# 126 moves in the order of the steps of the first block's scan, on a five-engine kernel with one written order

## The chip, the cores and the metric

The kernel runs on one core of a Trainium2 chip. The metric is device time in microseconds (us) of one execution. Before the change the median of three runs is 1972.53 us (1971.71 to 1975.39). One execution was also taken by the hardware profiler; times inside the kernel are of that one.

## The reference, cut to what matters

The model is two blocks, of which only the first is touched. Its token mixer projects 512 latent and 256 context rows and runs a chunked state-space scan in both directions, beside an attention branch:

```python
p_lat = h_lat @ w_in ; p_ctx = h_ctx @ w_in                   # 1024 wide in; 512 and 256 rows
xbc = silu(dwconv_centred(xbc_raw, conv_w, conv_b))           # three taps along the rows
cs = cumsum(dt * -exp(a_log))                                 # per head, in each chunk of 128 rows
states = einsum('bcsgn,bgrcs,bcsgrp->bcgrpn', bc, exp(cs[..., -1:] - cs), xc)
states[z] = sum_c chunk_decay[z, c] * states[c]               # entering states, by recurrence
scores = (cc @ bc^T)[:, :, None] * exp(segsum(la))            # 128 x 128 per head and chunk
y = scores @ xc + (cc * exp(cs)) @ states                     # forward; the same flipped, added
ssd = rmsnorm((y + d_skip * xs) * silu(z), g)
out = (sigmoid(gate) * (ssd @ w_o_ssd) + sigmoid(gate2) * (att @ w_o_att)) @ w_out
```

The heads lie in four groups (g) of eight; there are four latent chunks (c) and two directions (d), and context chunks that give the first state.

## The kernel before

The Python function `order()` makes one list of 1574 steps, such as `('xbc', 2, 3)`. Each of the five engines has its own instruction program, made by walking this one list and issuing the part of each step that is the engine's. Within an engine the instructions run in the order of the list; between engines, semaphores stand where one reads what another made. So the list fixes what each engine does next and nothing else: an engine that comes to an instruction whose input is late stands still, with all behind it.

The list is first merged out of the groups by shares of work (`steps()`), then shaped by a table of moves, AHEAD_OF. The steps of the stretch in question, about 57 to 518 us of the run:

- `xbc g i` and `z m`: products with h on PE (lines 1002, 1003, 1013), 8 k-steps of three fp32r passes (high by high, low by high, high by low). Weights come in blocks of 128x1024: a DMA issued by SP into one of four raw buffers, a cast to the high half on ACT (line 1576), and the low half by subtraction on POOL (lines 3068, 3069) two blocks ahead of use.
- `taps`, `conv`: the convolution's three taps, one on ACT and two on DVE (2163, 2166), then its silu (DVE 2461).
- `xt`, `bt`: transposes on PE (1332, 1341), copied out by ACT (1703, 1710).
- `xw g d n`: rows scaled by their decay on DVE (2214), into a ring of four buffers.
- `state g d n`: a PE product (1349) into PSUM bank 3 or 4; DVE stores it (2474 for n = 0) or adds it to the decayed state before (2480). That decay is done on ACT for d = 0 (1724, eight instructions) and on POOL for d = 1 (3131).
- `load`: SP brings cumulative sums into the buffer ec (3303); `cap` clips them (DVE 2496), `decay` takes the exponential (ACT 1733, eight instructions), `cb` is the PE product C B (1357), `cbm` its mask (DVE 2490), `cscale` scales C (DVE 2502), `scale` weighs the scores (DVE 2508).
- `out g c`: the output products of a chunk (PE 1372, reading ec and st); `keep` adds the skip (DVE 2516).
- `zgate`, `zsum`: the silu of z, its product and the sum of squares (ACT 1740, 1745; DVE 2204, 2527, 2533, 2536).
- `tm`, `k`, `q`, `gate`: the attention's products (lines 1103, 1104, 1110) and the first gate product.

PSUM banks are rings: 0, 1, 2 and 7 for the products, 3 and 4 for the transposes and states, 5 for `out`, 6 for `cb`; `xbc 1 2` uses banks 3 and 4 by exception. The order of the weight blocks, and with it that of the DMAs and the splits, follows the order of the steps that read them.

```python
self.order = order()
for s in plan.order:
    k = s[0]
```

Of the kernel before, what the change touches and what calls it, by code (L numbers as in the profile page):

```python
# [407 lines left out]
]  # L408


def order():
    o = steps()
    for step, other in AHEAD_OF:
        o.remove(step)
        o.insert(o.index(other), step)
    i = o.index(("state", 0, 1, 1)) + 1
    for s in AMID_FIRST_STATES:
        if s in o:
            o.remove(s)
    o[i:i] = AMID_FIRST_STATES  # L420
    for step in (("xbc", 1, 2), ("xbc", 1, 3), ("xbc", 1, 4), ("xbc", 1, 5)):
        o.remove(step)
    o.insert(o.index(("out", 0, 0)), ("xbc", 1, 2))
    o.insert(o.index(("conv", 1, 0)) + 1, ("xbc", 1, 3))
    o.insert(o.index(("conv", 1, 1)) + 1, ("xbc", 1, 4))
    o.insert(o.index(("load", 4)) + 1, ("xbc", 1, 5))
    for n in range(4):
        o.remove(("z", n))
    for step, other in (("z", 3), ("xw", 1, 0, 2)), (("z", 2), ("xw", 1, 0, 1)), (("z", 0), ("out", 0, 3)), (("z", 1), ("out", 0, 3)):
        o.insert(o.index(other), step)  # L430
    for step in (("taps", 1, 4), ("conv", 1, 4), ("taps", 1, 5), ("conv", 1, 5)):
        o.remove(step)
        o.insert(o.index(("out", 0, 3)), step)
    for x in ("taps", "conv"):
        a, b = o.index((x, 1, 2)), o.index((x, 1, 3))
        o[a], o[b] = o[b], o[a]
    return o


# [149 lines left out]
class Plan:  # L589


    def __init__(self):
        self.order = order()
        self.blocks, self.first, self.upto, self.pair, self.loads = [], {}, [], [], []
        i = 0
# [2951 lines left out]
```

## Time and profile before

| | |
|---|---|
| median of 3 runs | 1972.53 us |
| profiled execution's span | 1970.0 us |
| PE busy, share of the span | 1925.6 us, 98% |
| DVE, ACT, POOL busy | 1198.0, 923.5, 945.3 us |
| granted TensorE clock | full in all 40 slices |

The profiled execution's own time is its span, 1970.0 us: no time outside of the span is recorded for it. That is 2.5 us below the median of the runs. "Busy" is the share of time in which the engine executed something, and the idle time of an engine counts only where the next thing to end waits for it. With PE at 98%, the views to read are those of PE's short gaps: a timeline row of PE carries in brackets how long the engine was idle before it and who released it.

### The profile page before, as it was taken

To read this page: it belongs to the slowest core of one execution; us is meant where nothing else is said; L and a number is where in the kernel's file an instruction comes from. 1 tells how busy PE (TensorE), PEld (TensorE's weight loads), DVE (VectorE), ACT (ScalarE), POOL (GpSimd) and SP (SyncE) were. 2 spreads that over 40 slices of the span, in tenths; PEclk is the share of its full clock that TensorE was granted. 3 is DMA by queue.
4 is the path that set the end of the run, shared out by engine and by line. 5 is a ranking of instruction groups with operands and counts; after the bars stand their busy time and mean duration, and the time that the engine had idled before them with its cause. 6 is when DMAs were issued, how large, how long until landed. Compare 5 with 4: busy or idle time off the path is not lost.

```text
span 1970.0 us, 28999 instructions
## 1 busy us (share of the span) xinstructions
PE 1925.6 (98%) x11395; PEld 1595.0 (81%) x11395; DVE 1198.0 (61%) x1932; ACT 923.5 (47%) x1747; POOL 945.3 (48%) x702
## 2 busy tenths in 40 slices
PE   6999999999999999999999999999999999999998
PEld 5878787888788878888888888888688777889986
DVE  6587979694566646664544440345765575876664
ACT  4555756564455544233434342344655454534442
POOL 1343323234534226564444444454474561788883
PEclk9999999999999999999999999999999999999999
DMA  8256353543321117664332334335122323233333
GB/s 310 76 168 191 110 182 117 182 145 105 107 62 55 43 56 285 226 227 158 96 107 86 107 85 148 99 115 187 55 74 81 82 55 115 85 98 97 89 121 138
DMA packets 92327, 242.48 MB, mean 123 GB/s; under 512 B 28192, under 2 KB 31392, under 8 KB 90784
## 3 DMA queue, kind: packets, MB, share of 16 engines
q1 hardware_dynamic: 89312, 232.24, 37.3%
q10 hardware_dynamic: 2880, 8.39, 1.1%
q8 instruction: 90, 1.47, 0.3%
q14 instruction: 45, 0.37, 0.1%
HBM read 223.14 MB, written 14.29 MB: 121 GB/s over the span
## 4 chain that ended last, share of the span: by engine, by line
PE 89%; DVE 3%; POOL 3%; ACT 2%; DMA 1%; issue 1%; SPq 0%; ACTq 0%; DVEq 0%
PE ps L1002 21%; PE ps L1003 20%; PE ps L1013 20%; PE ps L1372 3%; PE ps L1447 2%; PE ps L1434 2%; PE ps L1038 1%; PE ps L1037 1%; PE ps L1422 1%; PE ps L1349 1%; PE ps L1048 1%; PE ps L1509 1%; PE ps L1103 1%; PE ps L1110 1%; PE ps L1104 1%; POOL wlo L3069 1%
## 5 line engine op out<-in xcount | busy, mean ns | idle before, releaser
L3068 POOL TENSOR_TENSOR wlo<-raww,whi 128x512 fp32r<-128x512 f32 x217 | 303.6, 1399 | 668.3 <-ACT whi L1576 667.8
L1576 ACT CAST whi<-raww 128x1024 fp32r<-128x1024 f32 (+2 forms) x299 | 295.4, 995 | 197.3 <-PE ps L1013 134.4
L3069 POOL TENSOR_TENSOR wlo<-raww,whi 128x512 fp32r<-128x512 f32 x217 | 309.7, 1427 | 0.0
L1002 PE MATMUL ps<-hT_h,whi 128*128 128x512 f32 (+1 forms) x688 | 251.3, 374 | 2.4 <-DVE st L2480 1.7
L1003 PE MATMUL ps<-hT_l,whi 128*128 128x512 f32 (+1 forms) x688 | 244.6, 365 | 0.0
L1013 PE MATMUL ps<-hT_h,wlo 128*128 128x512 f32 (+1 forms) x688 | 152.4, 364 | 0.0
L1002 PEld LDWEIGHTS ps<-hT_h,whi 128*128 128x128 f32 x688 | 129.8, 189 | 27.3 <-issue 3.4
L1003 PEld LDWEIGHTS ps<-hT_l,whi 128*128 128x128 f32 x688 | 129.9, 189 | 21.9 <-issue 1.7
L1013 PEld LDWEIGHTS ps<-hT_h,wlo 128*128 128x128 f32 x688 | 119.2, 189 | 20.7 <-issue 0.5
L1002 PE MATMUL ps<-h_h,whi 128*128 128x512 f32 x336 | 130.7, 389 | 0.0
L1003 PE MATMUL ps<-h_l,whi 128*128 128x512 f32 x336 | 130.7, 389 | 0.0
L1002 PE MATMUL ps<-H_h,whi 128*128 128x512 f32 x320 | 127.2, 398 | 0.6 <-DVE sq L2204 0.4
L1003 PE MATMUL ps<-H_l,whi 128*128 128x512 f32 x320 | 124.8, 390 | 0.0
L3072 POOL TENSOR_TENSOR wlo<-raww,whi 128x768 fp32r<-128x768 f32 (+2 forms) x47 | 85.3, 1821 | 41.2 <-ACT whi L1576 41.1
L2163 DVE SCALAR_TENSOR_TENSOR ua<-ps,vc,ua 128x511 f32<-128x511 f32 x44 | 33.0, 750 | 107.1 <-ACT ua L1604 107.1
L1733 ACT ACTIVATE ec<-ec,la 128x128 f32<-128x128 f32 x256 | 77.6, 389 | 30.0 <-DVE ec L2496 30.0
L1013 PE MATMUL ps<-h_h,wlo 128*128 128x512 f32 x336 | 83.0, 389 | 0.0
L1013 PE MATMUL ps<-H_h,wlo 128*128 128x512 f32 x320 | 79.0, 389 | 0.0
L2189 DVE TENSOR_REDUCE small<-ps 128x1 f32<-128x513 f32 (+1 forms) x64 | 48.2, 754 | 46.9 <-PE ps L1427 38.5
L1611 ACT ACTIVATE Pm<-ps,small 128x513 f32<-128x513 f32 (+1 forms) x64 | 47.6, 745 | 57.6 <-DVE small L2189 57.3
L1003 PEld LDWEIGHTS ps<-h_l,whi 128*128 128x128 f32 x336 | 63.1, 188 | 13.1
L1013 PEld LDWEIGHTS ps<-h_h,wlo 128*128 128x128 f32 x336 | 63.1, 188 | 13.1
(642 smaller groups left out, 4863.8 us busy)
## 6 DMA issues: line engine op xcount, KB each, us to landing
ec<-csd SPq DMA_DIRECT2D x32, 1024.0 KB, 8.2
raww<-in_w_up SPq DMA_DIRECT2D x44, 512.0 KB, 3.6
modr<-in_w_mod SPq DMA_DIRECT2D x32, 512.0 KB, 5.9
raww<-in_w_xbc SPq DMA_DIRECT2D x24, 512.0 KB, 3.8
raww<-in_w_gl SPq DMA_DIRECT2D x24, 512.0 KB, 3.9
raww<-in_w_z SPq DMA_DIRECT2D x16, 512.0 KB, 3.6
raww<-in_w_g SPq DMA_DIRECT2D x16, 512.0 KB, 3.6
raww<-in_w_os SPq DMA_DIRECT2D x16, 512.0 KB, 4.0
```

The costliest lines, as they stand in the source:

```text
L1002: e.matmul(o, whi[:, i, c], hi(k)[:, t0:t1], start=(k == 0), stop=False)
L1003: e.matmul(o, whi[:, i, c], lo(k)[:, t0:t1], start=False, stop=False)
L1013: last = e.matmul(o, wlo[:, i, c], hi(k)[:, t0:t1], start=False, stop=(k == kt - 1))
L1372: last = e.matmul(o, x(slice((r + half) * 64, (r + half) * 64 + 64)), w[:, r + half, :], start=(i == 0), stop=(i == 3))
L1434: last = e.transpose(ps[:, b, j * 128:(j + 1) * 128], Pm[:, (i % 2) * 4 + j, 1 + kb * 128:1 + (kb + 1) * 128], ident)
L1576: e.copy(o, x.rearrange("p (k c) -> p k c", c=64) if p == plan.first["dt", 0] else x).then_inc(*w_high.mark(("high", p)))
L1611: e.activation(dst, S, ACT.Exp, bias=sm[:, 1:2], accum_out=sm[:, 2:3]).then_inc(*a_func.mark(event, *drained))
L1733: last = e.activation(E[:, r, :], E[:, r, :], ACT.Exp, bias=la[:, c, h:h + 1])
L2189: e.tensor_reduce(sm[:, 1:2], S, AXX, ALU.max, negate=True).then_inc(*v_step.mark(event))
L3068: e.tensor_tensor(o[:, 0:512], x[:, 0:512], h[:, 0:512].bitcast(F32), ALU.subtract).then_inc(*p_wlow.mark(("first half", p)))
L3069: e.tensor_tensor(o[:, 512:1024], x[:, 512:1024], h[:, 512:1024].bitcast(F32), ALU.subtract).then_inc(*p_wlow.mark(("split", p), ("raw fre ...
L3072: e.tensor_tensor(o, x, h.bitcast(F32), ALU.subtract).then_inc(*p_wlow.mark(("first half", p), ("split", p), ("raw free", p)))
```

## The change

A new table, LAST_MOVES, is applied at the end of `order()`: for each pair, the first step is taken out of the list and put directly ahead of the second. There are 126 pairs. The list has the same 1574 steps after it, and the steps at positions 59 to 518 stand in another order. No instruction is added or taken away, and nothing else in the kernel is changed. (Line numbers in the changed kernel are 48 higher behind the table, 51 higher behind the loop.)

```diff
+LAST_MOVES = [
+    (('gate', 0), ('qout', 1)), (('zgate', 15), ('rope',)), (('zsum', 13), ('z', 15)), (('load', 17), ('zsum', 12)),
...
+    (('dt', 0), ('dt', 1)),
+]
...
+    for step, other in LAST_MOVES:
+        o.remove(step)
+        o.insert(o.index(other), step)
     return o
```

Three places are shown as instructions. The first is DVE in group 0, behind the last of the `cap` steps of chunk 0. Before (st is a state's sum, cbm the mask, the line 2502 is cscale, 2508 scale, the line 2163 begins `taps 1 0`):

```order
L2480 TENSOR_TENSOR st<-stt__97,ps 128x512
L2496 TENSOR_TENSOR ec<-ec,csm 128x1024
L2490 TENSOR_TENSOR cbm<-ps,cst 128x128 x2
L2502 TENSOR_TENSOR ec<-ec,CTs_86 128x1024
L2480 TENSOR_TENSOR st<-stt__97,ps 128x512 x2
L2502 TENSOR_TENSOR ec<-ec,CTs_86 128x1024
L2508 TENSOR_TENSOR ec<-ec,cbm 128x1024 x2
L2163 SCALAR_TENSOR_TENSOR xsl_83<-ps,vc,xsl_83 128x511
```

And after:

```order
L2531 TENSOR_TENSOR st<-stt__97,ps 128x512 x2
L2547 TENSOR_TENSOR ec<-ec,csm 128x1024
L2541 TENSOR_TENSOR cbm<-ps,cst 128x128 x2
L2531 TENSOR_TENSOR st<-stt__97,ps 128x512 x2
L2553 TENSOR_TENSOR ec<-ec,CTs_86 128x1024
L2559 TENSOR_TENSOR ec<-ec,cbm 128x1024
L2547 TENSOR_TENSOR ec<-ec,csm 128x1024
L2553 TENSOR_TENSOR ec<-ec,CTs_86 128x1024
L2559 TENSOR_TENSOR ec<-ec,cbm 128x1024
L2214 SCALAR_TENSOR_TENSOR xsl_83<-ps,vc,xsl_83 128x511
```

The last two state sums of the group moved ahead of the first `cscale`, and a `cap` of the next chunk (`cap 0 1 0`) moved ahead of the second `cscale` and `scale`.

The second is PE in group 1, where the product `z 3` ends (its last row is the eight by wlo) and `xbc 2 0` begins. Before (rows with xw and xwc are states, the row with CTs_87 is `cb 1`):

```order
L1013 MATMUL ps<-hT_h,wlo 128x512 x8
L1349 MATMUL ps<-xwc,Btok 128x512 x2
L1349 MATMUL ps<-xw,Btok 128x512 x2
L1349 MATMUL ps<-xwc,Btok 128x512
L1357 MATMUL ps<-CTs_87,BTs_85 128x128 x4
L1349 MATMUL ps<-xwc,Btok 128x512
L1002 MATMUL ps<-hT_h,whi 128x512
```

And after:

```order
L1064 MATMUL ps<-hT_h,wlo 128x512 x8
L1400 MATMUL ps<-xw,Btok 128x512
L1400 MATMUL ps<-xwc,Btok 128x512 x2
L1400 MATMUL ps<-xw,Btok 128x512 x2
L1408 MATMUL ps<-CTs_87,BTs_85 128x128 x4
L1400 MATMUL ps<-xwc,Btok 128x512 x2
L1053 MATMUL ps<-hT_h,whi 128x512
```

Seven states now stand behind `z 3` where six stood: `state 1 1 1` was moved behind that product.

The third is DVE in group 3, from the `cscale` pair of chunk 1 on (2496 is cap, 2508 scale, 2516 keep). Before:

```order
L2502 TENSOR_TENSOR ec<-ec,CTs_87 128x1024 x2
L2496 TENSOR_TENSOR ec<-ec,csm 128x1024
L2508 TENSOR_TENSOR ec<-ec,cbm 128x1024 x2
L2516 SCALAR_TENSOR_TENSOR yg<-xsl_83,vc,ps 128x128 x4
L2496 TENSOR_TENSOR ec<-ec,csm 128x1024 x2
```

And after:

```order
L2553 TENSOR_TENSOR ec<-ec,CTs_87 128x1024 x2
L2547 TENSOR_TENSOR ec<-ec,csm 128x1024
L2567 SCALAR_TENSOR_TENSOR yg<-xsl_83,vc,ps 128x128 x4
L2559 TENSOR_TENSOR ec<-ec,cbm 128x1024
L2547 TENSOR_TENSOR ec<-ec,csm 128x1024
L2559 TENSOR_TENSOR ec<-ec,cbm 128x1024
L2547 TENSOR_TENSOR ec<-ec,csm 128x1024
```

`keep 3 0` moved ahead of both `scale` steps of chunk 1, and `cap 3 2 0` in between them.

## Rows read from the trace of the kernel before

**Rows 1.** The page: span, busy time by engine, chain that ended last.
```profile
span 1970.0 us, 28999 instructions
PE 1925.6 (98%) x11395; PEld 1595.0 (81%) x11395; DVE 1198.0 (61%) x1932; ACT 923.5 (47%) x1747; POOL 945.3 (48%) x702
PE 89%; DVE 3%; POOL 3%; ACT 2%; DMA 1%; issue 1%; SPq 0%; ACTq 0%; DVEq 0%
```
**Rows 2.** Waits of PE, 60 to 520 us: us in total, times, longest.
```profile
PE ps L1002 <- DVE st L2480: 1.7, 1, 1.7
...
PE ps L1372 <- DVE ec L2508: 0.8, 1, 0.8
```
**Rows 3.** Timeline, 124 to 131 us: start, us, what [idle before <-releaser].
```profile
127.23 0.47 PE L1002 MATMUL ps<-hT_h,whi 128*128 128x512 f32 x1 [1.71 <-DVE st L2480]
...
124.27 1.66 DVE L2502 TENSOR_TENSOR ec<-ec,CTs 128x1024 f32<-128x1024 f32 x1
125.86 1.27 DVE L2480 TENSOR_TENSOR st<-stt__97,ps 128x512 f32<-128x512 f32 x2
...
128.19 4.55 DVE L2508 TENSOR_TENSOR ec<-ec,cbm 128x1024 f32<-128x1024 f32 x2
...
127.44 1.98 POOL L3068 TENSOR_TENSOR wlo<-raww,whi 128x512 fp32r<-128x512 f32 x1 [2.59 <-ACT whi L1576]
129.38 2.27 POOL L3069 TENSOR_TENSOR wlo<-raww,whi 128x512 fp32r<-128x512 f32 x1
```
**Rows 4.** Timeline, 135 to 149 us, PE and DVE.
```profile
135.75 0.66 PE L1372 MATMUL ps<-ec,xtok 128*64 128x128 f32 x8
147.97 0.66 PE L1372 MATMUL ps<-ec,xtok 128*64 128x128 f32 x8
...
143.04 2.35 DVE L2508 TENSOR_TENSOR ec<-ec,cbm 128x1024 f32<-128x1024 f32 x2
145.31 0.73 DVE L2163 SCALAR_TENSOR_TENSOR xsl<-ps,vc,xsl 128x511 f32<-128x511 f32 x1
...
147.66 0.68 DVE L2461 SCALAR_TENSOR_TENSOR xsl<-sq,xsl 128x512 f32<-128x512 f32 x1
```
**Rows 5.** Timeline of PE, 184 to 189 us.
```profile
185.49 1.05 PE L1341 MATMUL ps<-cst,BTs 128*128 128x128 f32 x6 [0.33 <-ACT xtok L1703]
```
**Rows 6.** Timeline, 203 to 212 us, PE, DVE and POOL.
```profile
203.95 1.88 PE L1349 MATMUL ps<-xwc,Btok 128*128 128x512 f32 x4
...
209.33 1.13 PE L1349 MATMUL ps<-xwc,Btok 128*128 128x512 f32 x2 [0.86 <-DVE st L2480]
...
211.65 0.79 PE L1002 MATMUL ps<-hT_h,whi 128*128 128x512 f32 x1
...
208.60 0.68 DVE L2480 TENSOR_TENSOR st<-stt__97,ps 128x512 f32<-128x512 f32 x1
...
206.71 1.42 POOL L3131 TENSOR_TENSOR stt__97<-st,etot 128x512 f32<-128x512 f32 x1 [2.91 <-DVE st L2480]
```
**Rows 7.** Timeline of PE, 307 to 311 us.
```profile
307.94 2.39 PE L1349 MATMUL ps<-xw,Btok 128*128 128x512 f32 x4
```
**Rows 8.** Timeline of PE, 408 to 421 us.
```profile
408.25 1.10 PE L1349 MATMUL ps<-xwc,Btok 128*128 128x512 f32 x2 [1.22 <-DVE xwc L2214]
...
420.23 0.66 PE L1372 MATMUL ps<-ec,xtok 128*64 128x128 f32 x8 [0.76 <-DVE ec L2508]
```
**Rows 9.** DVE in one window: us, busy (instructions), granted clock, DMA share, GB/s.
```profile
404.00:420.00 16.00, 15.65 (x22) 1.00 0.26 84
```
**Rows 10.** Timeline, 425 to 433 us, DVE, PE and POOL.
```profile
429.24 1.23 DVE L2508 TENSOR_TENSOR ec<-ec,cbm 128x1024 f32<-128x1024 f32 x1 [1.39 <-ACT ec L1733]
...
432.69 0.66 PE L1372 MATMUL ps<-ec,xtok 128*64 128x128 f32 x8
...
431.58 2.25 POOL L3069 TENSOR_TENSOR wlo<-raww,whi 128x512 fp32r<-128x512 f32 x1
```
**Rows 11.** SP's loads of ec issued at 424.0 and 424.4 us: issue to landing.
```profile
DMA to landing us min/median/max: 5.8/7.6/9.5
```

More of the change, by code:

```diff
@@ L408 @@
 ]
+LAST_MOVES = [
+    (('gate', 0), ('qout', 1)), (('zgate', 15), ('rope',)), (('zsum', 13), ('z', 15)), (('load', 17), ('zsum', 12)),
+    (('out', 3, 3), ('keep', 3, 2)), (('z', 12), ('tmout', 'w_v', 0, 5)), (('k', 9), ('z', 12)),
+    (('scale', 3, 3, 1), ('k', 9)), (('scale', 3, 3, 0), ('cscale', 3, 3, 1)), (('cbm', 3, 3), ('tm', 'w_v', 0, 5)),
+    (('keep', 3, 1), ('cbm', 3, 3)), (('tm', 'w_v', 0, 3), ('tmout', 'w_v', 0, 3)),
+    (('cap', 3, 2, 1), ('decay', 3, 2, 0)), (('load', 16), ('cap', 3, 2, 1)), (('out', 3, 1), ('load', 16)),
+    (('cap', 3, 2, 0), ('scale', 3, 1, 1)), (('load', 15), ('cap', 3, 2, 0)), (('keep', 3, 0), ('scale', 3, 1, 0)),
+    (('tmout', 'w_v', 0, 0), ('cbm', 3, 1)), (('out', 3, 0), ('load', 14)), (('scale', 3, 0, 0), ('cscale', 3, 0, 1)),
+    (('kout', 8), ('cbm', 3, 0)), (('cscale', 3, 0, 0), ('cap', 3, 0, 1)), (('zsum', 10), ('xw', 3, 1, 4)),
+    (('xw', 3, 1, 3), ('z', 11)), (('zgate', 10), ('xw', 3, 1, 3)), (('zsum', 8), ('zgate', 9)),
+    (('xw', 3, 0, 4), ('state', 3, 0, 1)), (('z', 10), ('zgate', 8)), (('state', 3, 0, 0), ('state', 3, 1, 0)),
+    (('xw', 3, 0, 2), ('state', 3, 0, 0)), (('keep', 2, 3), ('xt', 3, 1)), (('z', 9), ('xt', 3, 0)),
+    (('load', 13), ('xt', 3, 4)), (('scale', 2, 3, 1), ('taps', 3, 4)), (('xbc', 3, 5), ('scale', 2, 3, 0)),
+    (('load', 12), ('cscale', 2, 3, 1)), (('cbm', 2, 3), ('decay', 2, 3, 1)), (('cap', 2, 3, 1), ('decay', 2, 3, 0)),
+    (('cap', 2, 2, 1), ('taps', 3, 2)), (('keep', 2, 1), ('xbc', 3, 3)), (('load', 11), ('xbc', 3, 2)),
+    (('cscale', 2, 1, 0), ('cbm', 2, 1)), (('taps', 3, 0), ('xbc', 3, 1)), (('cscale', 2, 0, 0), ('decay', 2, 0, 1)),
+    (('zsum', 7), ('state', 2, 1, 4)), (('cap', 2, 0, 1), ('zsum', 7)), (('cap', 2, 0, 0), ('cap', 2, 0, 1)),
+    (('zsum', 5), ('state', 2, 0, 4)), (('cb', 2), ('zgate', 6)), (('cbm', 2, 0), ('cb', 2)),
+    (('xw', 2, 1, 4), ('state', 2, 0, 3)), (('xw', 2, 1, 3), ('zsum', 4)), (('xw', 2, 1, 2), ('z', 6)),
+    (('state', 2, 1, 0), ('xw', 2, 1, 1)), (('load', 9), ('xt', 2, 3)), (('xw', 2, 0, 0), ('load', 9)),
+    (('z', 5), ('xw', 2, 0, 0)), (('taps', 2, 5), ('conv', 2, 4)), (('scale', 1, 3, 0), ('cscale', 1, 3, 1)),
+    (('z', 4), ('scale', 1, 3, 0)), (('out', 1, 2), ('cbm', 1, 3)), (('cap', 1, 3, 1), ('conv', 2, 3)),
+    (('cap', 1, 3, 0), ('cap', 1, 3, 1)), (('taps', 2, 3), ('xbc', 2, 4)), (('conv', 2, 2), ('keep', 1, 1)),
+    (('load', 8), ('scale', 1, 2, 0)), (('cbm', 1, 2), ('decay', 1, 2, 1)), (('cscale', 1, 2, 0), ('cap', 1, 2, 1)),
+    (('xbc', 2, 3), ('decay', 1, 2, 0)), (('conv', 2, 1), ('cap', 1, 2, 0)),
+    (('scale', 1, 1, 0), ('cscale', 1, 1, 1)), (('load', 6), ('cap', 1, 1, 1)), (('cap', 1, 1, 0), ('conv', 2, 0)),
+    (('cscale', 1, 0, 0), ('decay', 1, 0, 1)), (('cap', 1, 0, 1), ('decay', 1, 0, 0)), (('xbc', 2, 0), ('zsum', 3)),
+    (('state', 1, 1, 4), ('xbc', 2, 0)), (('cap', 1, 0, 0), ('state', 1, 1, 4)), (('state', 1, 0, 4), ('zgate', 3)),
+    (('cb', 1), ('state', 1, 0, 4)), (('state', 1, 0, 3), ('xw', 1, 1, 3)), (('state', 1, 1, 1), ('state', 1, 0, 2)),
+    (('zsum', 0), ('state', 1, 1, 1)), (('xw', 1, 1, 1), ('xw', 1, 0, 2)), (('zgate', 1), ('state', 1, 0, 1)),
+    (('z', 2), ('state', 1, 1, 0)), (('zgate', 0), ('z', 2)), (('xt', 1, 0), ('bt', 1)),
+    (('xt', 1, 4), ('out', 0, 3)), (('load', 5), ('xt', 1, 4)), (('taps', 1, 5), ('conv', 1, 4)),
+    (('taps', 1, 4), ('z', 1)), (('scale', 0, 3, 0), ('taps', 1, 2)), (('load', 4), ('scale', 0, 3, 0)),
+    (('cbm', 0, 3), ('load', 4)), (('out', 0, 2), ('conv', 1, 3)), (('decay', 0, 2, 1), ('cscale', 0, 2, 1)),
+    (('scale', 0, 2, 0), ('decay', 0, 2, 1)), (('keep', 0, 1), ('scale', 0, 2, 0)), (('cap', 0, 2, 1), ('xbc', 1, 4)),
+    (('cap', 0, 2, 0), ('cap', 0, 2, 1)), (('out', 0, 1), ('cscale', 0, 1, 1)), (('scale', 0, 1, 0), ('out', 0, 1)),
+    (('decay', 0, 1, 1), ('scale', 0, 1, 0)), (('load', 3), ('cbm', 0, 1)), (('cap', 0, 1, 1), ('decay', 0, 1, 0)),
+    (('taps', 1, 1), ('conv', 1, 0)), (('xbc', 1, 2), ('scale', 0, 0, 1)), (('load', 2), ('cscale', 0, 0, 1)),
+    (('cap', 0, 1, 0), ('load', 2)), (('scale', 0, 0, 0), ('cap', 0, 1, 0)),
+    (('cscale', 0, 0, 0), ('scale', 0, 0, 0)), (('decay', 0, 0, 0), ('state', 0, 1, 3)),
+    (('xw', 0, 1, 4), ('xbc low', 1, 1)), (('xw', 0, 0, 4), ('state', 0, 1, 2)),
+    (('cap', 0, 0, 0), ('state', 0, 0, 2)), (('xw', 0, 1, 3), ('cap', 0, 0, 0)), (('cb', 0), ('state', 0, 1, 1)),
+    (('xw', 0, 1, 2), ('state', 0, 0, 1)), (('xw', 0, 1, 0), ('bt', 0)), (('xw', 0, 0, 0), ('xw', 0, 1, 0)),
+    (('load', 0), ('conv', 0, 5)), (('xbc', 0, 5), ('taps', 0, 5)), (('dt', 2), ('xbc', 0, 2)),
+    (('dt', 0), ('dt', 1)),
+]
```

## The prediction, made before the changed kernel was run

> **What bounds the kernel now.** I read the page first: PE is busy 1925.6 of 1970.0 us and carries 89% of the chain that ended last [rows 1]. No instruction is added or removed, so the change can only act through PE's gaps in its own stretch. The second view is therefore PE's waits there. The longest are 1.7 us for a state's sum on DVE, 1.2 for the scaled rows xwc, and 0.8 for a `scale` ahead of an output product [rows 2, 8]; each of them happens once. The third view is the timeline at each wait, which shows who was late and by how much. What a reader should see: these three add up to 3.7 us, and with the smaller ones at the edges of each group the whole that a perfect order could give back is some 6 us, 0.3% of the span.
>
> Everything below is worked out in the profiled execution, whose own time is its span of 1970.0 us, 2.5 us under the median of the runs. A change of this kernel under 0.2%, 3.9 us, can't be told from none.
>
> **The change, place by place** (minus is faster).
>
> *Group 0, `xbc 1 2`.* This product uses banks 3 and 4, so PE must wait until the last two states are summed: idle 1.71 us until 127.23, while DVE did `cscale 0 0 0` from 124.27, then the two sums from 125.86 to 127.13 [rows 3]. After, both sums stand ahead of that `cscale`, and DVE does `xw 0 1 3` and `cap 0 0 0` in earlier idle time. I place the second sum's end at 126.2: a `cscale` taken away (1.66) would give 125.5, but PE ends the last state only there, and the sums follow one by one. So PE starts 0.9 earlier. Then the price. `taps 1 1` (four rows of DVE) and `cap 0 1 0` now run ahead of things they ran behind. In the old trace the taps rows took from 145.31 to 147.66, 2.35 us, behind `scale 0 1 1`, which ended at 145.39 (143.04 and 2.35); `out 0 1` began at 147.97 [rows 4]. After, the same 2.35 stand ahead of that `scale`, so it is ready at 145.39 + 2.35 = 147.7, or 147.9 with `cap 0 1 0`'s small change to the queue, while PE would now want it at 147.97 - 0.9 = 147.1. `out 0 1` waits 0.8 and the gain is gone. The first `out` of the group, at 135.75 before and 134.85 after, is covered: its `scale 0 0 1` moves from 132.74 (128.19 and 4.55) by one `cap`, about 1.2, and by the 0.3 by which the longer run of 4.55 may shift, to some 134.2. Net 0, from -0.9 (the taps turn out hidden) to +1.2 (the cover of 0.65 gone too, see the rival).
>
> *Group 1, transposes.* `xt 1 4` now goes ahead of `out 0 3`, so its copy on ACT is finished while PE does the output; before, PE stood 0.33 us for such a copy [rows 5], and twice 0.2 further on. I take -0.3; -0.65 at best, 0 at worst.
>
> *Group 1, states.* Each sum needs the decayed state before it, and the banks are two, so a state may go to PE only when the one two ahead is summed. Before, PE waited 0.86 at 209.33 for the sum of 208.60, itself behind a decay on POOL of 1.42 [rows 6], and 0.5 once more. After, `state 1 1 1` is on the far side of `z 3`. PE leaves `z 3` 0.87 us earlier, at 203.1, but with four links of the reverse chain ahead of it where three were: state 0.87 (four rows, two states, take 1.80 to the next row and 1.88 in all), sum 0.69, then twice decay 1.42 and sum 0.69 with about 0.2 of semaphore on each side, in all 203.1 + 0.87 + 0.69 + 2 x 2.5 = 209.65; DVE has a sum of squares and a gate product of about 1.4 us between them; then `state 1 1 4`, 0.87. That makes 211.95 for `xbc 2 0` against 211.65 before [rows 6]. The place is counted from PE's arrival, which the transposes bring 0.3 forward: 211.95 - 211.35 = 0.6, and I write +0.55, since DVE's arrival may move with it a little. The bounds: 0 if DVE's insertions fall in gaps, +1.5 if POOL's decay waits behind a weight split of 1.3 to 2.
>
> *Group 2.* The transposes behind `z 4` and `z 5` wait less: four gaps of under 0.2 us each, I take -0.15, at most -0.35, at worst +0.5 (they now come sooner behind the convolution). At the end of the states, four rows that need 1.75 took 2.39 [rows 7]; `cb 2` now stands between them and gives the sum 0.8 us to end: -0.35, between -0.6 and 0.
>
> *Group 3.* PE waited 1.22 at 408.25 for xwc, and again 0.76 at 420.23 for the `scale` of `out 3 0` [rows 8]. The moves put `zsum 10` (0.6 on DVE) ahead of `xw 3 1 4`, so the first of these grows by +0.65. But the second ends last on DVE, which was busy 15.65 of the 16 us from 404 to 420 [rows 9] and has the same work in that time after: `out 3 0` starts at 420.1 either way, and what went into the first wait comes out of the second. Net 0, from -0.8 (DVE's idle time before 404 used) to +0.8.
>
> *Group 3, chunk 2.* `cap 3 2 0` waits for its load and now stands ahead of `scale 3 1 1`, on which `out 3 1` waits. The loads were issued at 424.0; the first landed 5.8 us later [rows 11], at 429.8. The `cap` then ends at 430.9 and the `scale` at 432.1, where before it ended at 430.47 (429.24 and 1.23). `out 3 1` started at 432.69 [rows 10]. Alone this is hidden with 0.4 to spare, so the cost is between 0 and +0.8; I take +0.3, because POOL is splitting at that time.
>
> Here a row and a rule are weighed. Beside POOL, two `scale` steps took 4.55 us instead of 2.35, and POOL's two splits 1.98 and 2.27 [rows 3, 4]. A later split beside one `cap` took 2.25 as well [rows 10]. The Trainium skill (SBUF — State Buffer, Who interferes with whom) says that a DVE instruction with two SBUF inputs contends with a GpSimd one that reads SBUF, for whole instructions, and that who issues first decides. The rows agree: 1.98 + 2.27 and 4.55 overlap almost wholly, as turns taken would. By the rule the `cap` and `scale` of this place would each let a split of 1.3 pass and `out 3 1` would be late by 0.8, which makes the sum +0.6 rather than +0.1.
>
> *The end of the stretch.* `gate 0` goes ahead of `qout 1`; the swap of the second q is issued later behind SP's weight load, but its cast on ACT comes after gate work in any case, with about 1.2 us left. `z 9`, `z 12`, the loads and the splits moved with them are all many microseconds ahead of use: 0. The moves at the front (`dt 0`, `dt 2`, `xt 0 4`) trade one gap of 0.3 for another: 0.
>
> **Sum.** 0 - 0.3 + 0.55 - 0.15 - 0.35 + 0 + 0.3 + 0 = +0.05 us: 1970.05 in the profile's terms, 1972.6 as a median. The waits change place and stay.
>
> **Rivals.**
>
> 1. *The waits go and are not given back.* Then 0.9 (`xbc 1 2`), 0.65 (transposes of group 1), 1.3 (its states), 0.35 and 0.5 (group 2), 1.2 and 0.8 (group 3): 5.7 us, 1966.8. For it: DVE has 39% of idle time over the span [rows 1], and nearly all of PE's waits are for DVE, which the new order feeds earlier. Against it: in groups 0 and 3 the same steps that leave one wait stand ahead of the next `scale`.
>
> 2. *The other side: more of DVE's steps ahead of an output fall beside POOL's splits.* The place is DVE's `scale` ahead of `out 0 0`, `out 0 1`, `out 3 0` and `out 3 1`. The price is what rows 3 and 4 differ by, 4.55 - 2.35 = 2.2 us for a pair. It decides as soon as `scale` is less than 2.2 us ahead of PE, and after the change I have 0.65, -0.8, -0.8 and 0.4. The four lose 1.55, 2.2, 2.2 and 0.8 against my sum if all meet a split: 6.7, though `out 0 0`'s loss then covers most of `out 0 1`'s, so 5.0, or 1977.6. For it: the two rows of 3. Against it: a split takes some 4 us even so (1.98 and 2.27), and one output follows the other by 12.2 us (135.75 to 147.97), so that all four meet one is unlikely.
>
> 3. *Most moves do nothing.* A move past steps of other engines changes no engine's order, so only a few tens of the 126 touch anything PE waits for, and those waits stay too: 1972.5. It gives the same time as the forecast, by another way.
>
> **How the numbers follow.** The forecast 0.52, rival 1 0.23, rival 2 0.13, rival 3 0.12. The forecast's own range is -2.5 to +3: 1970 to 1975.5; rival 1 gives part of its sum more often than all, so half of it lies between 1968.6 and 1967. The range of 8 in 10 is 1967.5 to 1976. Faster by over 3.9 us: most of rival 1, and the lower tail, 0.23. Slower by as much: rival 2's upper part, 0.11. Within: 0.66. The likeliest is 1972.5.
>
> **What would show it.** In the new profile: (a) the wait of `xbc 1 2` for line 2531 falls from 1.71 to about 0.8, and `out 0 1` shows a wait for line 2559 of about 0.8; if that isn't there, rival 1 gains. (b) A wait of 0.5 to 1 us inside the seven states behind `z 3`, with `xbc 2 0` at 211.5 to 212. (c) `out 3 0` at 420 whatever stands before. (d) `out 3 1` waiting 0 to 0.8. (e) If `scale` rows of over 2 us stand ahead of several outputs that wait for them, rival 2 is right. I'm wrong if PE's busy time changes, if the difference arises behind 520 us, or if two or more of the old waits are gone with nothing new.

## The result, and the profile after

The changed kernel takes 1977.2 us (median of 20 runs, 1974.84 to 1981.92) against 1972.67 (20 runs, 1971.41 to 1975.4). The ratio is 1.0022, 95% interval 1.0016 to 1.0028: slower by 0.2%, outside of the range that was given. The profiled execution has a span of 1973.5 us, 3.5 more than before.

The page after, with the lines that answer to [rows 1]; PE's busy time has not grown:

```profile
span 1973.5 us, 28995 instructions
PE 1924.4 (98%) x11395; PEld 1595.5 (81%) x11395; DVE 1208.2 (61%) x1932; ACT 922.7 (47%) x1747; POOL 954.5 (48%) x702
PE 87%; DVE 5%; POOL 3%; ACT 2%; DMA 1%; issue 1%; SPq 0%; ACTq 0%; DVEq 0%
```

DVE is busy 10.2 us longer and POOL 9.2 with the same instructions. The chain that ended last goes through DVE for 5% of the span, not 3%. PE's waits from 60 to 525 us, to be held against [rows 2] (us in total, times, longest):

```profile
PE ps L1423 <- DVE ec L2559: 3.0, 3, 1.5
PE ps L1400 <- DVE xw L2265: 2.4, 1, 2.4
PE ps L1400 <- DVE xwc L2265: 1.9, 1, 1.9
PE ps L1053 <- DVE st L2531: 0.8, 1, 0.8
```

The wait that was cut is the last line: 0.8, where [rows 2] have 1.7. The first three are what came in its place: 3.0 where PE waited 0.8 for a `scale` before, one wait of 2.4 in group 1 where there were two of 0.50 and 0.86, and 1.9 for xwc where it was 1.2. Where the time goes is seen by the start of each output product against the same start before (PE's rows of ec in the timeline; executions differ at the start of the run by up to 0.7 us, two of those below by 0.9 and 2.1, so what counts is the step from one to the next):

| start of | before | after | difference | step |
|---|---|---|---|---|
| out 0 0 | 135.75 | 134.76 | -0.99 | -0.99 |
| out 0 1 | 147.97 | 148.55 | +0.58 | +1.57 |
| out 0 3 | 180.42 | 181.44 | +1.02 | +0.44 (xt 1 4 now ahead of it) |
| out 1 0 | 228.83 | 229.72 | +0.89 | -0.13 |
| out 2 0 | 327.83 | 328.54 | +0.71 | -0.18 |
| out 3 0 | 420.23 | 421.95 | +1.72 | +1.01 |
| out 3 1 | 432.69 | 435.63 | +2.94 | +1.22 |

The difference stays at 2.9 up to 560 us; the last 0.6 arises behind, where PE waits 0.9 instead of 0.3 for one row of DVE (qp_l) in a part that wasn't changed. Timeline of PE after, at 126, 148, 209, 410 and 435 us. The first row holds the gain, the others the new waits:

```profile
126.25 0.47 PE L1053 MATMUL ps<-hT_h,whi 128*128 128x512 f32 x1 [0.83 <-DVE st L2531]
...
148.55 0.66 PE L1423 MATMUL ps<-ec,xtok 128*64 128x128 f32 x8 [1.50 <-DVE ec L2559]
...
209.41 1.10 PE L1400 MATMUL ps<-xw,Btok 128*128 128x512 f32 x2 [2.41 <-DVE xw L2265]
...
410.39 1.10 PE L1400 MATMUL ps<-xwc,Btok 128*128 128x512 f32 x2 [1.92 <-DVE xwc L2265]
...
435.63 0.66 PE L1423 MATMUL ps<-ec,xtok 128*64 128x128 f32 x8 [1.15 <-DVE ec L2559]
```

The first started 0.98 earlier than in [rows 3]. Then DVE after, from there up to the `scale` for which 148.55 waited:

```profile
126.07 1.22 DVE L2553 TENSOR_TENSOR ec<-ec,CTs 128x1024 f32<-128x1024 f32 x1
127.20 1.22 DVE L2559 TENSOR_TENSOR ec<-ec,cbm 128x1024 f32<-128x1024 f32 x1
128.34 2.32 DVE L2547 TENSOR_TENSOR ec<-ec,csm 128x1024 f32<-128x1024 f32 x1
130.58 2.31 DVE L2553 TENSOR_TENSOR ec<-ec,CTs 128x1024 f32<-128x1024 f32 x1
...
136.29 0.74 DVE L2214 SCALAR_TENSOR_TENSOR xsl<-ps,vc,xsl 128x511 f32<-128x511 f32 x1
...
139.66 1.52 DVE L2512 SCALAR_TENSOR_TENSOR xsc__88<-sq,xsc__88 128x256 f32<-128x256 f32 x1
...
147.07 1.22 DVE L2559 TENSOR_TENSOR ec<-ec,cbm 128x1024 f32<-128x1024 f32 x1
```

DVE has no idle time of note in these 20 us. Two rows of 1.2 take 2.3, and one of 0.42 takes 1.52, each beside a split of POOL. Before, the splits cost DVE nearly as much in this stretch, only on other rows: the `scale` pair of 4.55 in [rows 3], and this pair of `cap`, which takes 2.35 elsewhere:

```profile
135.98 3.44 DVE L2496 TENSOR_TENSOR ec<-ec,csm 128x1024 f32<-128x1024 f32 x2
```

`scale 0 1 1` ends at 148.29; PE wanted it at 147.05 and starts at 148.55.

### The profile page after: what moved, and what is told of

Read it like the earlier page. It is cut to its first block, busy times and chain, and to the rows that moved or that the text cites. A ratio compares the mean times of both kernels' runs of the same rounds, so it can differ in the third digit from the quotient of the medians.

```text
span 1973.5 us, 28995 instructions
## 1 busy us (share of the span) xinstructions
PE 1924.4 (98%) x11395; PEld 1595.5 (81%) x11395; DVE 1208.2 (61%) x1932; ACT 922.7 (47%) x1747; POOL 954.5 (48%) x702
## 4 chain that ended last, share of the span: by engine, by line
PE 87%; DVE 5%; POOL 3%; ACT 2%; DMA 1%; issue 1%; SPq 0%; ACTq 0%; DVEq 0%
PE ps L1053 20%; PE ps L1054 20%; PE ps L1064 19%; PE ps L1423 3%; PE ps L1498 2%; PE ps L1485 2%; PE ps L1400 1%; PE ps L1089 1%; PE ps L1088 1%; PE ps L1473 1%; PE ps L1099 1%; PE ps L1560 1%; PE ps L1154 1%; POOL wlo L3120 1%; PE ps L1057 1%
## 5 line engine op out<-in xcount | busy, mean ns | idle before, releaser
L3119 POOL TENSOR_TENSOR wlo<-raww,whi 128x512 fp32r<-128x512 f32 x217 | 311.9, 1437 | 663.2 <-ACT whi L1627 662.7
L3120 POOL TENSOR_TENSOR wlo<-raww,whi 128x512 fp32r<-128x512 f32 x217 | 312.5, 1440 | 0.0
```

What stands on the lines that cost most here:

```text
L3119: e.tensor_tensor(o[:, 0:512], x[:, 0:512], h[:, 0:512].bitcast(F32), ALU.subtract).then_inc(*p_wlow.mark(("first half", p)))
L3120: e.tensor_tensor(o[:, 512:1024], x[:, 512:1024], h[:, 512:1024].bitcast(F32), ALU.subtract).then_inc(*p_wlow.mark(("split", p), ("raw fre ...
```

## The experiments

Each time below is the median of 8 to 12 runs, held against the median of the kernel before in the same batch (21 to 35 runs); a pair in brackets is the 95% interval of the ratio. A "step" is that of the table above, out of the one profiled execution.

A spell of low clock, below, is a stretch in which the granted TensorE clock is 0.50, the lower of its two levels (1.2 GHz). Each one seen inside the profiles lasted 3.4 us and cost about 1.7 us (in the step to out 1 0, +1.57 in e3 with one and -0.13 after without). One more begins in the last 2 to 5 us of every profile, in the kernel before too, and is not counted here. The runs agree with spells of this size: those of the kernel before lie near 1971.5, 1973.0 and 1975.0, with a mean granted clock of 0.999, 0.998 and 0.997, and 1.7 us are 0.0009 of the span.

**Which group costs.** Parts of the table alone:

```diff
-    for step, other in LAST_MOVES:
+    for step, other in LAST_MOVES[91:]:     # e1, group 0; e2, from group 3 on: LAST_MOVES[:33]
```

> Only the moves of group 0 (positions 59 to 177) are applied. Theory A (three separate places cost the time: out 0 1, the states of group 3, out 3 1): the product xbc 1 2 starts about 1.0 us earlier than before, out 0 1 starts about 0.6 later (148.55 against 147.97), everything behind keeps +0.6, span +0.6 (1970.6). Theory B (the loss is one of alignment, and arises anywhere once the order is disturbed): the span differs by something else, above all behind 180 us, by more than 1 us.

Measured: 1973.33 us (11 runs) against 1973.14; ratio 1.000 (0.9991 to 1.0008). The step at out 0 1 is +1.55 and nothing is added behind it up to the end of group 3: theory A. The span, 1972.0 and not 1970.6, has a spell at 1298 in it.

> Only the moves from group 3 on (positions 391 to 518). Theory A: out 3 0 starts 1.0 us later than before and out 3 1 2.2 later, span +2.2 to +2.9 (1972.2 to 1972.9). Theory B or the rival that group 3 suffers only because it starts 0.7 us late after the earlier groups: under +1.0.

Measured: 1976.79 against 1973.14, 1.002 (1.0012 to 1.0029). The steps are +1.01 at out 3 0 and +2.37 at out 3 1, where one wait of 2.3 stands. Group 3 alone makes the kernel about as slow as all the moves do. The wait is twice that of the changed kernel (1.15), with the same order in this group. The rows show why: here POOL's split began ahead of the `cap`, there behind it. DVE and POOL in e2 (the changed kernel's rows stand further below, with the account of out 3 1):

```profile
431.77 2.17 DVE L2547 TENSOR_TENSOR ec<-ec,csm 128x1024 f32<-128x1024 f32 x1 [1.53 <-DMA ec<-csd]
433.86 2.29 DVE L2559 TENSOR_TENSOR ec<-ec,cbm 128x1024 f32<-128x1024 f32 x1
```

```profile
431.57 1.29 POOL L3119 TENSOR_TENSOR wlo<-raww,whi 128x512 fp32r<-128x512 f32 x1 [6.85 <-ACT whi L1627]
```

POOL was first by 0.20, took its usual 1.29, and both of DVE's rows took 2.2 to 2.3 instead of 1.2. A few tenths in the load's landing or in POOL's start thus decide between a wait of 1.1 and one of 2.3. The span, 1976.1, lay above the 1972.2 to 1972.9 that were expected: 1.1 are this wait, 1.7 a spell at 1303, and 1.1 a longer wait at 939 (1.74 instead of 0.59).

**Single places put back**, in the changed kernel:

```diff
+    o.remove(('cap', 3, 2, 0))
+    o.insert(o.index(('scale', 3, 1, 1)) + 1, ('cap', 3, 2, 0))          # e3
...
+    o.remove(('taps', 1, 1))
+    o.insert(o.index(('conv', 1, 1)), ('taps', 1, 1))                    # e4
```

> All 126 moves, but cap 3 2 0 again behind scale 3 1 1. In the changed kernel's trace scale 3 1 1 ended at 435.38, out 3 1 was wanted at 434.5 and waited 1.15. Theory A: the scale no longer stands behind the cap, is done by 431.7, the wait is gone, out 3 1 starts 1.15 earlier and the span falls by 1.15 (1972.3). Rival: the wait moves to the cap or decay ahead of out 3 2, and the span falls by less than 0.4.

Measured: 1976.53 against 1973.14, 1.0013 (1.0005 to 1.0022). Out 3 1 comes without a wait, step 0.00 instead of 1.22. Its profiled execution shows a spell of low clock directly behind the long wait of group 1, which hides the gain in its span (1974.8).

> All 126 moves, but taps 1 1 again behind out 0 1. In the changed kernel scale 0 1 1 was ready at 148.29 and out 0 1 waited 1.5. Without the 2.35 us of the four taps rows ahead of it: ready by 146.0, no wait, out 0 1 starts at 147.0, 1.0 earlier than in the kernel before, and 1.5 earlier than with all moves; span 1972.0. Rival: the taps rows, now later, hold up the bank of the product xbc 1 1 and so xbc 1 4, and the gain is given back by out 0 2 (span 1973.5).

Measured: 1974.54 against 1973.14, 1.0011 (1.0002 to 1.0019). The wait of 1.5 at out 0 1 is gone and out 0 1 starts at 146.71; the step is 0.00. PE's timeline there, with no idle time ahead of the row:

```profile
146.71 0.66 PE L1425 MATMUL ps<-ec,xtok 128*64 128x128 f32 x8
```

The rival (a bank held up) did not show: the difference is the same at out 0 2. So `taps 1 1` ahead of the `scale` is what gave the gain of this place back. The median is still above that of before, because the losses of groups 1 and 3 are all in it.

**How much of it is POOL beside DVE.** In both orders POOL's splits of the blocks of `xbc` (from `xbc 1 2` on), `z` and `k` were cut to 2 columns each. The low halves of these weights are then stale, so only the times are of use. Not cut were the blocks of the other products, one of which is split at about 401 and one at about 420, and the states' decays on POOL:

```diff
...
+                        r = 2 if p in thin else 512
-                        e.tensor_tensor(o[:, 0:512], x[:, 0:512], h[:, 0:512].bitcast(F32), ALU.subtract)
+                        e.tensor_tensor(o[:, 0:r], x[:, 0:r], h[:, 0:r].bitcast(F32), ALU.subtract)
```

> The changed order; POOL's two low splits of each block of the products xbc (from 1 2 on), z and k take 2 columns instead of 512 each, so the low halves of these weights are left stale and POOL hardly touches SBUF beside DVE. Theory C (the loss is DVE's steps meeting POOL's splits): out 0 1 and out 3 1 no longer wait (1.5 and 1.15 before); against the same cut in the old order (e6) out 3 1 is under 1.2 us later, not 2.9. Theory D (the order alone is worse): the gap to e6 at out 3 1 stays above 2.2.

> The order before the change with the same cut of POOL's splits. Both theories: the state's wait ahead of xbc 1 2 shrinks by up to 0.6 (a cscale of 1.66 becomes 1.21), the wait of 0.8 for out 3 0 goes to under 0.4, span 0.5 to 2 us under 1970.

Measured: e5 1974.28 against 1973.06 (1.0002, 0.9993 to 1.0011), e6 1972.05 (0.9993, 0.9984 to 1.0002). From out 0 0 to out 3 1 the full change loses 3.93 us against before. With the splits cut it loses 2.50. A spell of low clock at 408 makes up to 1.7 of that: less, if PE would have waited in that time anyway, as it did for 0.36 at out 3 0. So the loss without it is 0.8 at least, and 1.3 if out 3 0 then came as late as in the changed kernel (its step +1.01). The old order with the same cut differs from before by -0.04. PE's waits in e5 (same columns as above):

```profile
PE ps L1400 <- DVE xw L2265: 2.4, 1, 2.4
PE ps L1400 <- DVE xwc L2265: 1.9, 1, 1.9
...
PE ps L1423 <- DVE ec L2559: 0.6, 1, 0.6
```

The waits for the `scale` are 0.6 instead of 3.0, while those for xw and xwc have not moved. Place by place, the cut takes away 1.57 at out 0 1, 0.6 in group 2 and 0.5 at out 3 1 (its step is 0.73 instead of 1.22), 2.7 in all. There theory C holds. Up to out 3 0 the cut took nothing away: the step is +2.26, and e9 below, uncut and with a spell in the same place, has +2.27. It couldn't, since the rows of DVE that are slow in this stretch stand beside the split at 401 and the decays, which were not cut.

So e5 doesn't tell POOL from the order there; the rows do. From 397.10 before and 397.85 after up to the end of the `scale` for out 3 0, DVE has the same 30 rows in both kernels, in another order. DVE over this stretch, before and after (us, busy (instructions); the 31st is a row that overlaps the end by 0.1):

```profile
397.10:420.02 22.92, 21.14 (x94) 14.95 (x92) 22.37 (x31) 17.53 (x51) 7.85 (x6) 1.00 0.21 70
397.84:421.74 23.90, 21.31 (x94) 14.95 (x92) 23.23 (x31) 18.21 (x53) 6.91 (x6) 1.00 0.19 67
```

The columns are PE, PEld, DVE, ACT and POOL. The stretch starts at the same place, 27.1 to 27.2 us behind out 2 3, and takes 0.98 more, of which 0.86 is DVE being busy for longer with the same rows. The long ones before, then after, then POOL after:

```profile
401.82 1.18 DVE L2536 TENSOR_TENSOR acc<-acc,sq 128x512 f32<-128x512 f32 x1
403.52 1.18 DVE L2214 TENSOR_TENSOR xwc<-xtok,wdec 128x512 f32<-128x512 f32 x1
```

```profile
404.22 1.56 DVE L2578 TENSOR_TENSOR yg<-yg,sq 128x512 f32<-128x512 f32 x1
405.70 1.53 DVE L2265 TENSOR_TENSOR xwc<-xtok,wdec 128x512 f32<-128x512 f32 x1
411.47 1.03 DVE L2578 TENSOR_TENSOR yg<-yg,sq 128x512 f32<-128x512 f32 x1
```

```profile
405.18 1.50 POOL L3182 TENSOR_TENSOR stt__97<-st,etot 128x512 f32<-128x512 f32 x1
410.92 1.04 POOL L3182 TENSOR_TENSOR stt__97<-st,etot 128x512 f32<-128x512 f32 x1 [4.24 <-DVE st L2531]
```

Each of these rows takes 0.7 where POOL is idle. Over the 30 rows the excess over such short rows is 1.46 before and 2.34 after. So this loss too is rows of DVE that fell beside POOL, here beside the decays above all. That is read off the rows of one execution of each order; no run took the decays away.

My expectation for e6 was wrong: the wait for the state's sum stayed at 1.71, that for out 3 0 at 0.8, and its shortest run (1971.18) is that of the kernel before.

**The states of group 1, and the clock.**

> All moves, but xw 1 1 1 and state 1 1 1 ahead of z 3 again. The changed kernel has one wait of 2.4 us at 206.4 (before: 0.5 and 0.86), and in one profiled execution with it the granted clock fell to half for 3.4 us just behind it. Theory E (long waits bring on spells of low clock): with the wait cut in two short ones the time from out 0 3 to out 1 0 changes by only -0.1 to -0.5, but the median falls by 0.8 or more and the runs spread less (highest under 1980). Rival: the median falls by the same 0.1 to 0.5 only.

Measured: 1976.98 against 1973.06, 1.0022 (1.0013 to 1.0031). The edit (`xw 1 1 1` and `state 1 1 1` ahead of `z 3`) didn't touch the wait: it was still 2.4. DVE's rows named the real cause, `state 1 0 3` ahead of `xw 1 1 3`: DVE stood for ACT's decay with the rows queued behind that PE needed. So e9 puts those rows ahead again, and e12 makes this one swap in the kernel before:

```diff
+    o.remove(('state', 1, 0, 3))
+    o.insert(o.index(('xw', 1, 1, 3)), ('state', 1, 0, 3))               # e12, in the kernel before
```

> All moves, but xw 1 1 3 and xw 1 0 4 ahead of state 1 0 3 again. In the changed kernel's trace DVE stood 1.1 us for ACT's decay at 207.98 with these rows queued behind, and PE waited 2.4 for them. Theory E (a long single wait of PE costs itself and then, in about half of the executions, a spell of low clock behind it worth 1.7): the wait at 206.4 falls from 2.8 to at most 1.4 start to start, part of it comes back at the next state; out 1 0 0.3 to 1.0 earlier against out 0 3; no spell at 209; the median falls by more than the profile's difference, 1.0 or more. Rival: the median falls only by what the rows show.

Measured: 1975.67 against 1972.19, 1.0015 (1.0007 to 1.0024). The wait fell to 0.62 and the step from out 0 3 to out 1 0 from -0.13 to -1.36, with no spell there. The median lies 3.5 above before, where the changed kernel's lies 4.5 above.

> The kernel before with a single move: state 1 0 3 ahead of xw 1 1 3. Theory E: the two waits of 0.9 and 1.2 (start to start) at 206 to 208 become one of 2.4 to 3.0, out 1 0 starts 0.2 to 0.9 later, and the median rises by more than that, 0.8 to 2.0, with a spell of low clock at about 209 in some executions. Rival: nothing beyond the 0.2 to 0.9.

Measured: 1973.76 against 1972.19, 1.001 (1.0001 to 1.0019). PE in e12's timeline, and three stretches of it (us, busy time of PE, PEld, DVE, ACT and POOL with instructions, granted clock, DMA share, GB/s):

```profile
209.97 1.10 PE L1351 MATMUL ps<-xw,Btok 128*128 128x512 f32 x2 [2.41 <-DVE xw L2216]
210.91 1.68 PE L1351 MATMUL ps<-xwc,Btok 128*128 128x512 f32 x2
```

```profile
206.00:211.00 5.00, 2.59 (x7) 0.87 (x6) 3.78 (x7) 3.76 (x16) 1.04 (x1) 1.00 0.20 79
211.00:214.60 3.60, 3.60 (x12) 2.48 (x11) 2.66 (x6) 1.89 (x5) 1.04 (x1) 0.53 0.21 77
214.60:220.00 5.40, 5.40 (x24) 4.15 (x23) 4.55 (x8) 2.97 (x5) 0.00 (x0) 1.00 0.22 83
```

And DVE ahead of it:

```profile
208.54 0.69 DVE L2482 TENSOR_TENSOR st<-stt__97,ps 128x512 f32<-128x512 f32 x1 [1.22 <-ACT stt__97 L1726]
209.14 0.69 DVE L2216 TENSOR_TENSOR xw<-xtok,wdec 128x512 f32<-128x512 f32 x1
```

One swap makes one wait of 2.41 out of the two of 0.50 and 0.86, and a second row of states that took 1.02 to 1.1 elsewhere takes 1.68 at the low clock behind it. The step to out 1 0 is +2.49: 1.7 of clock, and 0.8 that the wait adds net.

> The single swap of e12 once more, on another chip or hour. Theory E: again one wait of 2.8 at 206, the median 0.8 to 2.0 above before, and a spell of low clock behind 209 or none in this one profile (half of the profiles with this wait so far had it).

Measured: 1974.29 against 1972.97, 1.0011 (1.0002 to 1.002), with the spell again:

```profile
211.80:215.20 3.40, 3.40 (x8) 1.70 (x7) 1.78 (x4) 2.50 (x7) 1.04 (x1) 0.50 0.03 9
```

Over all 19 profiles: a spell lies directly behind this wait in 6 of the 10 executions that have it (e3, e7, e8, e12, e13, e15) and in none of the 9 that have not. In group 3 a spell lies at 407 to 410 or at 436 to 438 in 4 of 11 executions with the new order there (e5, e9 twice, e10, e14), in none of 8 with the old. The runs say the same beyond the profiles: over the 11 runs of each, the mean granted clock was 0.9979 in e12 and 0.9976 in e15, against 0.9986 and 0.9982 for the kernel before in the same batch. The difference is worth 1.2 to 1.3 us (an estimate, 0.0006 of 1970), which is 0.7 of a spell per execution. Theory E holds for the place. That it is the length of the wait that matters is a strong sign and not shown by itself: another spell stands near 1300 us in 12 of the 19 profiles, where PE has no wait, and a wait of 1.9 at about 1425, which all 19 have, was followed by one in e17 alone.

**Group 3 up to out 3 0.** Three single steps put back in the changed kernel (each is first taken out of the list):

```diff
...
+    o.insert(o.index(('xw', 3, 0, 1)), ('z', 9))                         # e7
+    o.insert(o.index(('xw', 3, 1, 4)) + 1, ('zsum', 10))                 # e10
+    o.insert(o.index(('zgate', 9)), ('xw', 3, 0, 4))                     # e13
```

> All moves, but z 9 behind the transposes of group 3 again. In the changed kernel these transposes end at 389.3 instead of 383.5, and DVE's chain up to the scale of out 3 0 starts late. Theory A: out 3 0 starts 0.7 to 1.0 earlier than with all moves, the wait for xwc (1.9) may stay. Rival (zsum 10 ahead of xw 3 1 4 is the cause): out 3 0 not earlier by more than 0.3.

> All moves, but zsum 10 behind xw 3 1 4 again. Theory as predicted (DVE has the same work before out 3 0): PE's wait at 407.9 falls from 2.28 to about 1.6, and out 3 0 starts as late as with all moves (421.9 less what the start of the run differs). Rival: out 3 0 starts 0.6 earlier too.

> All moves, but xw 3 0 4 behind state 3 1 1 again. In the changed kernel DVE stands 1.9 us before 397.85 for the buffer of that row, with two sums queued behind it, and PE's wait at 398 is 0.9 start to start where it was 0.3. Theory F (the 1.0 us lost up to out 3 0 is DVE's idle time ahead of this row, because DVE's chain sets out 3 0): the wait at 398 falls to 0.3 to 0.5 and out 3 0 starts 0.5 to 1.0 earlier against out 2 3. Rival: DVE's chain loses its time elsewhere, and out 3 0 starts less than 0.3 earlier.

Measured: e7 1977.75 against 1973.06 (1.0026), step at out 3 0 +0.98; e10 1977.01 against 1972.19 (1.0022), step +0.83; e13 1978.01 against 1972.97 (1.003, 1.002 to 1.0041), step +1.98. None of them brings the 1.0 back (0.2 in e10). e10 confirms that out 3 0 waits for DVE: the wait for xwc fell from 1.92 to 1.12, and that of out 3 0 rose from 0.36 to 0.70. e13 refutes theory F: DVE's idle time of 1.9 ahead of 399 stayed (now ahead of a state's sum), PE's wait there went, and one of 2.34 came at 412.7:

```profile
409.26 1.10 PE L1402 MATMUL ps<-xwc,Btok 128*128 128x512 f32 x2 [0.99 <-DVE xwc L2267]
412.70 1.10 PE L1402 MATMUL ps<-xwc,Btok 128*128 128x512 f32 x2 [2.34 <-DVE xwc L2267]
```

> All moves, with five places as before: taps 1 1, xw 1 1 3 and xw 1 0 4, xw 3 0 4, zsum 10, cap 3 2 0. If these places hold the whole loss: no wait at out 0 1 or out 3 1, no single wait over 1.8 but the known ones; span 1969 to 1970.5 without a spell of low clock, median 1971 to 1972.5, as good as the selection in e11. If not (something else in group 3 costs): above 1973.

Measured: 1973.58 against 1972.97, 1.0002 (0.9993 to 1.0011), span 1971.1 with two spells of low clock, one at 407. The waits at out 0 1 and out 3 1 are gone, but the median is above 1973: by the test set beforehand, something else in group 3 costs. It is not seen in PE's step at out 3 0, +1.84, of which the spell makes up to 1.7, because PE came late to this output and did not wait. It is seen on DVE: the `scale` for out 3 0 ends 51.62 us behind the start of out 2 3, where it was 50.05 before and 51.07 after, and the excess of the 30 rows beside POOL is 2.32, as in the changed kernel. So `zsum 10` and `xw 3 0 4` together don't give the 1.0 back either. Two waits of 1.00 and 0.84 stand directly ahead of the spell at 407.

**A version that beats both.** The moves up to group 2 (`LAST_MOVES[33:]`) with the edits of e4 and e9, in e11 and again in e16; and group 0 alone with that of e4, in e17:

> The moves up to group 2 alone, with taps 1 1 behind out 0 1 and xw 1 1 3, xw 1 0 4 ahead of state 1 0 3 as before. Theory A: keeps the 1.0 of xbc 1 2, has none of the waits at out 0 1, of group 3 or of 206; span 1968.5 to 1969.2 without a spell of low clock, median 1.0 to 2.0 under before. Rival: the gain is under 0.5, because another wait takes it.

> The selection of e11 once more, to see whether its gain of 0.1% repeats. If it does: 0.7 to 2.0 us under before in the median. If it was chance: within 0.5.

> The moves of group 0 alone, with taps 1 1 behind out 0 1. Theory A: of e11's gain, the 1.0 us at xbc 1 2 is all of group 0's; span 1969.0 to 1969.4 without a spell of low clock, median 0.6 to 1.4 under before, and 0 to 0.6 over e16. Rival: the median gains nothing, the gain of e11 comes with fewer spells elsewhere.

Measured: e11 1971.06 against 1972.19, 0.999 (0.9982 to 0.9999); e16 1970.88 against 1972.92, 0.9989 (0.998 to 0.9998); e17 1970.47 against 1972.92, 0.9991 (0.9983 to 1.0). The gain is 0.1%, and the interval of e17 reaches 1.0. In e17 every output from out 0 0 on starts 0.97 to 1.00 earlier than before. The selection repeats, and in the median all of its gain is there with group 0 alone, although in the profile the selection gains 0.9 us more between out 0 3 and out 1 0.

## Why the prediction was wrong

The sum said +0.05 and the profile +2.9 in the stretch. What failed is the term for DVE's rows beside POOL, which the sum had at 0.2 us for `scale 0 1 1`, at nothing up to out 3 0, and at part of 0.3 at out 3 1. It measured 0.4 above the forecast, 0.9, and 1.1. The low clock behind the longer waits had no term at all. By its own steps:

- *`xbc 1 2` starts 0.9 earlier*: right, 0.98.
- *`out 0 1` waits 0.8 and the gain is gone, net 0*: the mechanism was right (e4: without `taps 1 1` there is no wait), the size wrong. It waited 1.5, the place cost +0.6 instead of 0. Of the 0.7 that the wait was too short, 0.4 are the `scale`, ready at 148.29 and not at 147.9: the splits at 138 fell beside the convolution's last rows, 1.10 and 1.52 instead of 0.68 and 0.43 (+1.5), where before they fell beside two `cap` (+1.1). The taps rows themselves took their 2.35. The rest is the 0.26 from the end of the `scale` to the start of the product, which I had left out.
- *Transposes and states of group 1, -0.3 + 0.55*: +0.31 against +0.25, and that is luck. `xt 1 4` ahead of `out 0 3` cost 0.44 there, and the rest gave 0.13. I had it as several delays of the reverse chain. It was one wait of 2.4 with another cause (e8, e9), which a look at DVE's order at `state 1 0 3` would have shown, and I had no price for the clock behind it.
- *Group 2, -0.5*: -0.18.
- *Group 3 up to out 3 0, net 0*: this is the step that failed most plainly. Its first half held (the wait for xwc grew from 1.22 to 1.92, forecast +0.65, and out 3 0 is set by DVE, e10). Its second half, "has the same work in that time after", did not. The work was the same 30 rows, but they took 23.9 us instead of 22.9, since other rows fell beside POOL and lost 2.34 instead of 1.46 there. The `scale` ended at 421.74, 1.73 later, of which 0.71 came with the start. DVE busy for 15.65 of 16 us [rows 9] says that it was the bound, not that the same rows take the same time in another order.
- *`out 3 1`, between 0 and +0.8, taken +0.3*: +1.22. I had weighed a rule against it and not taken it. The Trainium skill (SBUF — State Buffer, Who interferes with whom) says that a DVE instruction with two SBUF inputs contends with a GpSimd one that reads SBUF, and that the order of issue decides who waits. The trace agrees with it. DVE and POOL after, at this place:

```profile
431.91 1.23 DVE L2547 TENSOR_TENSOR ec<-ec,csm 128x1024 f32<-128x1024 f32 x1 [1.31 <-DMA ec<-csd]
433.05 2.32 DVE L2559 TENSOR_TENSOR ec<-ec,cbm 128x1024 f32<-128x1024 f32 x1
```

```profile
431.94 2.35 POOL L3119 TENSOR_TENSOR wlo<-raww,whi 128x512 fp32r<-128x512 f32 x1 [6.85 <-ACT whi L1627]
434.25 2.25 POOL L3120 TENSOR_TENSOR wlo<-raww,whi 128x512 fp32r<-128x512 f32 x1
```

POOL began 0.03 behind the `cap` and took 2.35 instead of 1.3; the `scale` then took 2.32 instead of 1.2. Each pays for the other's whole instruction: POOL's row ends 1.15 behind the end of the `cap`, and the `scale` 1.1 behind the end of POOL's row. In e2, with POOL first, the `cap` paid too (2.17). My 0.8 for this rule was a slip: if `cap` and `scale` each let a split of 1.3 pass, 432.1 becomes 434.7, 2.0 behind 432.69, and with one split it is 0.7. The runs have both cases, waits of 0.6 to 1.15 with the `cap` first (the changed kernel, e4, e7, e8, e13) and of 2.0 to 2.3 with POOL first (e2, e9, e10).

Of the signs, (a) was seen, though with a wait of 1.5 and not 0.8, and (e) as well; (b) to (d) were not: there was one wait of 2.4 in group 1 and `xbc 2 0` started at 212.56, out 3 0 came at 421.95, and out 3 1 waited 1.15.

Rival 2, on which I had put 0.13, was the right one in kind: more of DVE's steps ahead of an output fell beside POOL's work, and the splits that e5 cuts are worth 2.7 to 3.1 us of the 3.9 (e5, e6). I had set it at 5.0 and argued it down by the spacing of the outputs. Two of its four places, out 0 1 and out 3 1, were enough. At out 3 0 it was not the `scale` rows, as I had written, but state and gate rows ahead of them. That its 1977.6 lies so near to 1977.2 is partly luck, since some 1.1 of the measured time is the clock, which it did not have.

The median lies a further 1.1 behind the profile's difference (4.5 against 3.5), and the changed kernel's runs spread over 7.1 us, those of before over 4.0. The spells of low clock behind the longer waits account for this in direction and place, and the mean granted clock does so in size: 0.9974 over the 20 runs, against 0.9980 to 0.9986 in the five batches of the kernel before. That is 1.2 to 2.4 us more lost to the clock, an estimate from clocks that are given to 0.001 per run.

What stays open is which of the moves brought the rows of 404 to 411 beside POOL's decays (`z 9`, `zsum 10` and `xw 3 0 4` alone, and the last two together, did not undo it), and what besides a long wait brings on a spell.

## What to carry to other kernels

On a kernel whose bound engine is 98% busy, an order is worth its single longest waits: look in the new order for a helper engine's instruction that waits, and for what the bound engine needs that is queued behind it. When a step is moved on an engine that shares something with another, price it by the slow rows of the trace, not by the fast ones, wherever its cover is thinner than their difference; and "the same rows" is not "the same time" when they may fall beside the other engine's work. And apply a long table of moves in parts: here one place gave 1.0 us, and the places around it and in group 3 took that back and 3 more.

## What the runs showed of the hardware

A wait of 2.4 us on PE was followed by 3.4 us at the lower clock (granted clock 0.50) in 6 of 10 profiles, with full clock ahead of it and after. Such a spell cost 1.7 us, twice what the wait itself had added (0.8). Two waits of 0.5 and 0.9, about 1 us apart, were followed by one in none of the five profiles that have them; two of 1.00 and 0.84 were, in the one profile that has them (e14), and two of 0.73 and 0.64 at 515 to 519 in one of 19 (e15).

A row of DVE with two inputs in SBUF and a split on POOL took turns: with DVE first, `cap` 1.23 and the split 2.35; with POOL first, the split 1.29 and the `cap` 2.17. Which it was changed PE's wait from 1.15 to 2.29 with the same order of steps in that group (the changed kernel and e2).
